# GpSimd's split of a weight pack as two instructions in the attention stages of a two-layer decoder trunk

### Which function is being tuned?

```python
def reference(x, positions, attn_norm, w_in, sb_norm, swa_norm, sinks, w_out,
              mlp_norm, w_up, w_down, final_norm):
    B, S, _ = x.shape
    splits = np.cumsum([SB_W, SB_W, SB_W, SWA_Q_W, SWA_KV_W]).tolist()
    for l in range(DEPTH):
        h = rmsnorm(x, attn_norm[l])
        proj = jnp.einsum('bsd,de->bse', h, w_in[l])
        sb_q, sb_k, sb_v, sw_q, sw_k, sw_v = jnp.split(proj, splits, axis=-1)
        sb_o = stick_breaking_attention(...)          # 8 heads, causal, no softmax
        sw_o = sliding_window_sink_attention(...)     # 8 query heads, 2 kv heads, window 128
        mix = jnp.concatenate([rmsnorm(sb_o.reshape(B, S, SB_W), sb_norm[l]),
                               rmsnorm(sw_o.reshape(B, S, SWA_Q_W), swa_norm[l])], axis=-1)
        x = x + jnp.einsum('bse,ed->bsd', mix, w_out[l]).astype(x.dtype)
        h = rmsnorm(x, mlp_norm[l])
        u = jnp.square(jax.nn.relu(jnp.einsum('bsd,df->bsf', h, w_up[l])))
        x = x + jnp.einsum('bsf,fd->bsd', u, w_down[l]).astype(x.dtype)
    return rmsnorm(x, final_norm)
```

### What does the change do?

The steps CL of both layers, 22 in each, call a new function: the subtraction of 128x1024 is issued as two of 128x512, first the pack's chunks 0 to 3, then 4 to 7. The semaphore is incremented once, by the second. The splits of the transition and of the MLP stay whole.

```diff
@@ -921,6 +921,15 @@
                 pool.tensor_tensor(w[:, slot, 1], raw[:, p % 2], w[:, slot, 0].bitcast(F32), ALU.subtract
                                    ).then_inc(w_ready, 1)
 
+            def split_halves(n, p):
+
+                pool.wait_ge(w_hi, n + 1)
+                slot = slot_of(p)
+                for at_ in first_half:
+                    last = pool.tensor_tensor(w[:, slot, 1, at_], raw[:, p % 2, at_], w[:, slot, 0, at_].bitcast(F32),
+                                              ALU.subtract)
+                last.then_inc(w_ready, 1)
+
             def add_squares(k, c):
 
                 if c and (k % 2 or c < KC - 1) and (k < PASSES or c not in CLOSING):
@@ -960,7 +969,7 @@
             for l, plan in enumerate(PLANS):
                 for step, n in plan.steps:
                     if step == "CL":
-                        split(l * PACKS + n, n)
+                        split_halves(l * PACKS + n, n)
                     elif step == "XL":
 
                         h, at_ = n // 2, PIECE_COLUMNS[n % 2]
```

### What does the profiler show before the change?

How to read it: one execution, slowest core, us unless ns; L and a number is a source line. 1 busy time by engine, 2 the same in 40 slices (tenths; PEclk the granted TensorE clock), 3 DMA queues, 4 the chain that set the end, 5 groups by cost and what they waited for, 6 DMA issues and landing times.

```text
span 1198.8 us, 15532 instructions
## 1 busy us (share of the span) xinstructions
PE 1163.6 (97%) x5566; PEld 975.1 (81%) x5566; DVE 568.3 (47%) x792; ACT 583.7 (49%) x930; POOL 571.9 (48%) x308
## 2 busy tenths in 40 slices
PE   7999999989999999999999999899999999999996
PEld 5788888868888888888888888787888888888885
DVE  7766777755222222223354776869532222222224
ACT  5789888444223133233446988964431422322421
POOL 4445563564444434444645465455454444443450
PEclk9999998989999999999999999999999999999998
DMA  5111110223323222322322111011333232232322
GB/s 203 57 67 37 53 53 18 89 89 104 106 89 95 99 94 99 104 88 89 103 71 77 47 67 46 31 55 62 114 106 105 89 105 89 87 105 87 106 71 71
DMA packets 30155, 99.65 MB, mean 83 GB/s; under 512 B 3728, under 2 KB 5776, under 8 KB 30096
## 3 DMA queue, kind: packets, MB, share of 16 engines
q1 hardware_dynamic: 29664, 98.33, 24.7%
q10 hardware_dynamic: 432, 0.55, 0.1%
HBM read 96.77 MB, written 2.10 MB: 82 GB/s over the span
## 4 chain that ended last, share of the span: by engine, by line
PE 81%; ACT 6%; DVE 6%; issue 3%; DMA 1%; ACTq 1%; POOL 1%; DVEq 1%; POOLq 1%; SPq 0%
PE DW L428 23%; PE DW L430 22%; PE DW L429 22%; PE Z L580 2%; PE DW L518 1%; PE Z L428 1%; PE Z L430 1%; PE Z L429 1%; DMA raw<-in_weights 1%; DVE stage L1159 1%; PE Z L567 1%; POOL w L921 1%; PE O L593 1%; PE O L542 1%; ACTq L798 1%
## 5 line engine op out<-in xcount | busy, mean ns | idle before, releaser
L921 POOL TENSOR_TENSOR w<-raw,w 128x1024 fp32r<-128x1024 f32 x178 | 430.3, 2419 | 387.7 <-ACT w L686 383.6
L686 ACT ACTIVATE w<-raw 128x1024 fp32r<-128x1024 f32 x177 | 186.1, 1052 | 221.4 <-PE DW L430 201.4
L428 PE MATMUL DW<-xm,w 128*128 128x512 f32 x512 | 201.7, 394 | 6.1 <-POOL w L921 5.0
L429 PE MATMUL DW<-xm,w 128*128 128x512 f32 x512 | 200.3, 391 | 0.0
L430 PE MATMUL DW<-xm,w 128*128 128x512 f32 x512 | 200.2, 391 | 0.0
L428 PE MATMUL DW<-stage,w 128*128 128x512 f32 x512 | 199.4, 389 | 0.0
L429 PE MATMUL DW<-stage,w 128*128 128x512 f32 x512 | 199.2, 389 | 0.0
L430 PE MATMUL DW<-stage,w 128*128 128x512 f32 x512 | 199.2, 389 | 0.0
L1243 DVE TENSOR_TENSOR kf<-o 128x512 f32<-128x512 f32 x64 | 59.4, 928 | 199.6 <-ACT o L872 199.4
L1259 DVE TENSOR_TENSOR DW<-DW,probs 128x512 f32<-128x512 f32 x62 | 43.4, 700 | 224.1 <-PE DW L430 224.1
L428 PE MATMUL DW<-xa,w 128*128 128x512 f32 x296 | 118.9, 402 | 8.0 <-DVE xa L1030 7.7
(11 more groups left out here) (216 smaller groups left out, 1699.0 us busy)
## 6 DMA issues: line engine op xcount, KB each, us to landing
raw<-in_weights SPq DMA_DIRECT2D x179, 512.0 KB, 3.3
out_x<-x SPq DMA_DIRECT2D x16, 128.0 KB, 1.9
x<-in_x SPq DMA_DIRECT2D x6, 256.0 KB, 5.8
raw<-in_weights SPq DMA_DIRECT2D x2, 256.0 KB, 4.4
x<-in_x ACTq DMA_DIRECT2D x2, 256.0 KB, 5.2
work<-in_positions SPq DMA_DIRECT2D x1, 256.0 KB, 6.7
gains<-in_gains ACTq DMA_DIRECT2D x1, 28.0 KB, 3.9
inv_freq<-in_inv_freq SPq DMA_DIRECT2D x1, 0.5 KB, 6.8
```

The lines of the kernel that those rows point to most:

```text
L428: pe.matmul(bank, w[:, slot, 0, k], rhs[:, 0, c], start=start, stop=False)
L429: pe.matmul(bank, w[:, slot, 0, k], rhs[:, 1, c], start=False, stop=False)
L686: act.activation(w[:, slot_of(at_layer), 0], raw[:, p % 2], ACT.Identity).then_inc(w_hi, 1)
L921: pool.tensor_tensor(w[:, slot, 1], raw[:, p % 2], w[:, slot, 0].bitcast(F32), ALU.subtract).then_inc(w_ready, 1)
```

### What were the times without the change?

| | |
|---|---|
| device time, median of 3 | 1198.19 us (1197.87 to 1198.79) |
| the profiled execution | 1200.59 us, span 1198.8 us |
| PE (TensorE matmul) busy | 1163.6 us, 97% |
| DVE (VectorE) busy | 568.3 us, 47% |
| ACT (ScalarE) busy | 583.7 us, 49% |
| POOL (GpSimd) busy | 571.9 us, 48%, of it 430.3 us in 178 splits |

### Did it help?

Change in run time: -0.48%.

| | before | after |
|---|---|---|
| device time, median of 6 | 1198.26 us | 1193.04 us (1191.83 to 1193.70) |
| the profiled execution | 1200.59 us, span 1198.8 us | 1193.07 us, span 1191.3 us |
| POOL busy | 571.9 us | 581.4 us |

The ratio is 0.9952, 95% interval 0.9942 to 0.9963: 5.2 us or 0.5% faster.

A forecast was written before the change was run, and what follows sets the result against it. TensorE was taken to work 97% of the span, waiting in attention only for short links. Of 2.4 us that could go, 2.0 us gained less 0.4 us for longer splits gave 1.6 us: 1196.6 us, range 1192.8 to 1200.0 us.

The forecast's parts named there:

- a time within 0.2% of before: Whole kernel: device time within 0.2% of before, chance 0.45, against 0.38 for faster and 0.17 for slower by over 0.2%.
- The mechanism: Attention stages: VectorE subtractions reading two SBUF operands wait while GpSimd subtracts; a mid-split boundary cuts each wait by up to 1.3 us.
- The cost: GpSimd, 44 splits: two halves take about 2.7 us against 2.42, 12 us in all; 0.4 us subtracted from the gain.
- The danger that I named: Attention stages: delayed second halves hold up low parts and softmax scaling on GpSimd, TensorE waits before each head; 1201 us.
- Layer 1: Second layer's attention: TensorE waits 0.8 us behind a VectorE subtraction and 0.9 us behind the query tile, which could go.
- the long links: Sweep end and transition to the MLP: TensorE's waits for ScalarE and GpSimd's splits have whole splits or none, and stay.
- The strongest rival: the clock: TensorE, posed with the experiments: the gain is fewer stretches at 1.2 GHz by chance of the schedule; no chance given.

### Why was the prediction wrong?

**The outcome.** The change made the kernel 5.2 us faster (1198.26 to 1193.04 us, ratio 0.9942 to 0.9963), because VectorE instructions with two SBUF operands, which stand still while GpSimd subtracts, get through at the boundary in the middle of a split. With each of the 44 splits cut late, into 7 chunks and 1 and so into as many instructions, the kernel took 1198.7 us, between 1.7 us faster and 0.5 us slower than before. The waits seen in the traces account for about 4 of the 5.2 us. The forecast was 1196.6 us, 1.6 us gained. 1193.04 us lies just inside the range, but the gain was three times the forecast, and a time within 0.2% of before had been given a larger chance than a gain.

**The mechanism: right.** The forecast said that VectorE waits for GpSimd's instruction, not for a share of it, that it gets through between two instructions, and that each wait would be cut by up to 1.3 us. Measured, at most 1.1 us each: 2.49 to 1.38, 2.93 to 1.81, 2.20 to 1.10 us. The Trainium skill, SBUF — State Buffer, section SBUF: two separate sides, says that a VectorE instruction with two SBUF inputs contends with a GpSimd instruction that reads SBUF, and that whichever starts first has the shared pair of ports for its whole instruction. This case's traces agree: 0.69 us of work took 2.49 us behind a whole split, 1.38 us behind a half.

**The cost: right in size, and no loss seen.** I gave two halves 2.7 us against 2.42; they take 2.71. I put 0.4 us of that on the path, and no run shows a loss, though 0.4 us would not show: the kernel cut 7 to 1 pays the same on GpSimd and cannot be told from before. At one place the cost even helped, as told below. The danger that I named, halves pushed back until the softmax scaling is late for TensorE, did not come: TensorE's wait behind that scaling in layer 1 is 0.2 us before and after.

**Layer 1: nearly right.** From TensorE's waits of 0.8 and 0.9 us the forecast had 1.7 us there. With halves in layer 1 alone 2.2 us was gained (1.2 to 3.5 us): the two shortened subtractions passed 1.1 and 1.0 us on to TensorE, where its waits had been 0.9 and 0.8 us.

**The step that failed: the forecast held that the long links, where TensorE waits for GpSimd's splits in the transition to the MLP, stay, because the change leaves those splits whole.** The wait for the first pack of layer 0's MLP did not stay; it went from 3.6 us to 1.4. The trace names GpSimd's whole split as its releaser, and I took the name for the cause. In the trace of before, that split was late because it stands in GpSimd's order behind the squares of x, and these come at the pace of VectorE and ScalarE, after the norm. The split began 0.18 us after the square ahead of it, with no idle time to gain in itself:

```profile
243.59 1.28 POOL L928 TENSOR_TENSOR acc<-acc,rms_w 128x512 f32<-128x512 f32 x1 [1.07 <-ACT rms_w L706]
245.05 2.59 POOL L921 TENSOR_TENSOR w<-raw,w 128x1024 fp32r<-128x1024 f32 x1 [0.18 <-issue]
```

The norm, 20 us earlier, was held twice by GpSimd: a gain chunk by 1.9 us behind the last but one split of the attention stage (2.58 us for 0.69), and the norm's product by 2.0 us behind the first whole one of the transition (2.73 us). Halving the last two cut the first wait by 1.1 us, and with that the product came before the whole split and lost its wait altogether. These two splits alone, of 44, made the kernel 2.2 us faster (1196.37 us; 1.1 to 3.4 us by the interval). TensorE's waits at the transition fell there from 4.0 us (3.6, and 0.4 behind the gain chunk) to 2.6 us (1.4, and 1.2 that are new: the MLP's operands now stand behind whole splits, one of them for 2.94 us in place of 0.83). TensorE's matmuls gained about 1 us from 220 to 300 us on the trace with the first split of the transition halved, which is free of the stretch at 1.2 GHz told of below, as this one is.

**Getting ahead is more than a boundary.** With the first split of the transition halved in place of those two, the norm's product took 1.62 us in place of 2.73, the next instruction met the second half and took 1.62 in place of 0.69, and the time was 1198.2 us, the same as before. Neither did slipping ahead by one instruction help, as the cut 7 to 1 shows: the next one took 2.72 us. Three instructions follow each other there, each some 0.7 us long and 0.1 us apart, and only what brings the last of them ahead of the split saves the 2 us. The margin was small, and in part luck: with halves the last began 0.13 us ahead of the whole split, and that split itself came 0.5 us later after its forerunners (7.47 us against 6.93), because halves with VectorE between them take longer. By these figures the last instruction would else have stood behind the split; that is an estimate from the traces, and no run tests it alone.

**Where the 5.2 us are, then.** Layer 1: 2.2 us (halves there alone). Layer 0: 3.6 us (halves there alone), of which 2.2 us come from its last two splits. The parts sum to 5.8 us, within their intervals. The remaining 1.4 us or so of layer 0 was not taken apart by a run, but the traces show 0.8 us of it: between 130 and 160 us TensorE's matmuls gain 0.8 us on those of before, after the subtraction that went from 2.49 to 1.38 us, in both traces with halves in all of layer 0. They gain 0.3 us with the cut 7 to 1, and nothing in the three traces in which layer 0 has whole splits up to there. Two angle instructions of VectorE at 20 us are shorter too (1.83 to 0.76 and 2.76 to 0.82 us); TensorE is 0.3 us early after them, but unchanged starts differ by as much, so nothing is shown there. By the traces that is 0.8 us, about 1 us at the transition and 2.1 us in layer 1, some 4 us; the least that the interval of the whole change allows is 4.4 us.

**The strongest rival: the clock.** In layer 0 the trace before has 1.2 GHz for 6.8 us at 185.5 us and for 6.8 us at 247 us, that of after has neither; the granted clock (PEclk, the third figure from the end) from 240 to 256 us is 0.79 in the first and 1.00 in the second:

```profile
240.00:256.00 16.00, 12.43 (x43) 9.68 (x42) 9.23 (x11) 8.26 (x12) 13.33 (x8) 0.79 0.20 66
...
240.00:256.00 16.00, 13.43 (x57) 10.15 (x57) 12.04 (x8) 7.67 (x11) 13.32 (x7) 1.00 0.35 114
```

This explains part of the 7.5 us between the two traces, and it cannot be all of the 5.2 us between the medians. The execution profiled before had a mean granted clock of 0.990 and took 1200.6 us; most of the 27 executions of before had 0.992 to 0.994 and took 1197.2 to 1199.4 us; after the change 0.993 to 0.995 went with 1191.8 to 1193.7 us. At the same mean clock (0.993 or 0.994) the kernels are 5 to 6 us apart. And four traces have, the last 10 us of the run aside, no such stretch but one of 6.8 us in layer 1, from about 766 us on: their executions took 1193.1 us after the change, 1194.4 us with halves in layer 0 alone, 1195.7 us with the last two alone, and 1196.4 us with the first split of the transition halved in their place, a kernel whose median is that of before.

What the shorter wait at 247 us gives back through the clock stays open. Of the four traces in which TensorE waits 3.4 to 3.6 us there, three have the stretch at 1.2 GHz behind it and one has not (that with the first split of the transition halved), and none of the three with 1.4 us has it. From 220 to 300 us TensorE gained 3.7 us with the last two splits halved against the trace of before, which has the stretch, and about 1 us against the exception. The 2.2 us measured lies between the two, so the clock may give a part of it, and of the 5.2 us; no run shows how much.

### What carries over to other kernels?

VectorE instructions with two SBUF operands wait for the whole of a long GpSimd instruction that reads SBUF; where such an instruction is off the path and long, cut it in the middle, and look for chains of VectorE (a norm, a split of an operand) that it holds one link after the other. See that the last link of the chain gets ahead. When TensorE is released by some engine, ask what held that engine's order back before you write the wait off as untouched: the name beside a wait is its last link, and its cause here lay 20 us earlier on another engine. Count a saved wait on the next instruction too: it may only change hands.

### What did the runs show of the hardware?

- A VectorE instruction that waits for GpSimd got in between two GpSimd instructions issued back to back in all the cases read here: 1.38 and 1.62 us in place of 2.49 and 2.58. The pair pays for it: two of 128x512 took 2.98 us with a VectorE subtraction in between, and 2.53 us where none came.
- The cost of a second GpSimd instruction is small: on average, with VectorE's instructions in between, 128x512 twice takes 2.71 us, 128x896 and 128x128 2.73, 128x1024 once 2.40.
- TensorE's clock at 1.2 GHz comes and goes between executions of one kernel: the stretch at 185.5 us in the profiled execution of before is in no other of the traces, though the work was the same up to there in three of those.
